# Order of the first transfers, angles and key projections at the start of a decoder-layer kernel

**Profile.** The page is one execution under the profiler, slowest core; times in us unless marked ns, Lnnn a source line. Parts: engine busy times, 40 slices in busy tenths (PEclk is TensorE's granted clock), DMA queues, the critical chain, the costliest instruction groups (busy, mean ns, idle before and its releaser), DMA issues.

```text
span 1758.5 us, 30813 instructions; the slowest of 8 cores (1743.8 to 1758.5 us)
## 1 busy us (share of the span) xinstructions
PE 1663.0 (95%) x10080; PEld 842.6 (48%) x10080; DVE 889.9 (51%) x1397; ACT 897.7 (51%) x1538; POOL 390.5 (22%) x526
## 2 busy tenths in 40 slices
PE   2999999899899999999999999999999999999999
PEld 1777744444454444353355464444444444444444
DVE  3788733258898969869589602233412111121121
ACT  3788633577788888787787374745210110101000
POOL 0244474411110112200001000025332221222100
PEclk9999999999999999999999999999999999999999
DMA  9655975679934240324401846336555456484582
GB/s 173 225 194 195 234 102 109 108 89 140 132 50 55 31 54 15 41 37 70 73 11 20 135 106 108 49 52 105 95 84 84 75 81 111 72 156 96 115 191 78
DMA packets 181608, 173.66 MB, mean 99 GB/s; under 512 B 24272, under 2 KB 166864, under 8 KB 176848
## 3 DMA queue, kind: packets, MB, share of 16 engines
q0 software_dynamic: 130416, 94.87, 38.7%
q1 hardware_dynamic: 46144, 67.36, 13.2%
q10 hardware_dynamic: 4896, 9.46, 1.5%
HBM read 248.17 MB, written 18.35 MB: 152 GB/s over the span
## 4 chain that ended last, share of the span: by engine, by line
PE 77%; DVE 9%; DMA 4%; issue 4%; ACT 4%; POOL 1%; DVEq 0%; ACTq 0%; POOLq 0%; SPq 0%
PE ps L375 45%; PE ps L1073 12%; PE ps L1158 4%; DVE junkb L1243 4%; PE ps L1282 3%; PE ps L1266 3%; PE ps L1268 3%; PE ps L1176 2%; DMA wkv<-w_in 2%; DMA wbr<-w_m 1%; DVE xs L608 1%; PE ps L462 1%; ACT relu L1191 1%; DVE bis L1242 1%; DVE bis L1245 1%
## 5 line engine op out<-in xcount | busy, mean ns | idle before, releaser
L1243 DVE TENSOR_SCALAR_CACHE_REDUCE junkb<-S,bis 128x512 uint8<-128x512 f32 (+7 forms) x160 | 417.0, 2606 | 0.2 <-issue 0.2
L375 PE MATMUL ps<-hT,wl 128*128 128x512 bf16 x1536 | 346.4, 380 | 2.8 <-DMA wbr<-w_m 2.8
L1073 PE MATMUL ps<-hT,wf 128*128 128x512 bf16 x1280 | 302.7, 383 | 4.8 <-SPq L364 2.9
L1191 ACT ACTIVATE relu<-ps 128x1024 bf16<-128x1024 f32 x288 | 279.0, 1021 | 53.5 <-PE ps L1158 52.3
L375 PEld LDWEIGHTS ps<-hT,wl 128*128 128x128 bf16 x1536 | 150.5, 98 | 184.9 <-issue 6.3
L1849 ACT ACTIVATE sg<-ps 128x512 f32<-128x512 f32 x64 | 38.2, 597 | 332.1 <-PE ps L375 332.1
L1073 PEld LDWEIGHTS ps<-hT,wf 128*128 128x128 bf16 x1280 | 115.3, 98 | 156.1 <-issue 38.2
L1876 DVE TENSOR_TENSOR sg<-ps,sg 128x512 f32<-128x512 f32 x64 | 44.3, 692 | 283.1 <-PE ps L375 280.1
L1300 ACT ACTIVATE P<-ps 128x512 bf16<-128x512 f32 x288 | 163.2, 602 | 12.1 <-PE ps L1268 1.2
L1158 PE MATMUL ps<-ikT,iqb 64*128 64x512 bf16 x576 | 98.7, 410 | 22.3 <-ACT relu L1191 9.8
L1282 PEld LDWEIGHTS ps<-Vt,P 128*128 128x128 bf16 x1152 | 86.5, 98 | 63.1 <-issue 3.2
(11 more groups left out here) (209 smaller groups left out, 2038.6 us busy)
## 6 DMA issues: line engine op xcount, KB each, us to landing
x<-xall SPq DMA_DIRECT2D x32, 1024.0 KB, 6.2
wl<-w_in POOLq DMA_DIRECT2D x14, 2048.0 KB, 19.7
wf<-w_in POOLq DMA_DIRECT2D x24, 1024.0 KB, 10.1
wq<-w_in POOLq DMA_DIRECT2D x4, 2048.0 KB, 24.5
wf<-w_mkv POOLq DMA_DIRECT2D x8, 1024.0 KB, 12.8
wl<-w_out POOLq DMA_DIRECT2D x4, 2048.0 KB, 19.6
xo<-xown SPq DMA_DIRECT2D x32, 256.0 KB, 7.8
y<-ot ACTq DMA_DIRECT2D x32, 256.0 KB, 4.7
```

The source lines that it names most:

```text
L375: i = e.matmul(self.bank(b)[:, 0:n], lhsT=lhs(k), rhs=rhs(k), start=(k == 0), stop=(k == kc - 1))
L1073: i = e.matmul(b, lhsT=w[:, k, wc:wc + 128], rhs=self.hT[:, k, hs], start=(k == 0), stop=(k == 15))
L1191: e.activation(out=self.relu_of(i, n), in_=self.psum[:, b0:b0 + 2, :], func=AF.Relu).then_inc(self.ACT.mark("relu", i, n), 1)
L1243: e.tensor_scalar(out=self.junkb[:, 0:nk], in0=Sv, scalar1=mid, scalar2=0.5 - TOPK, op0=ALU.is_ge, op1=ALU.add, accum_out=cnt).then_inc(DV ...
```

**Starting point.**

- median of 3 runs (lowest to highest): 1755.77 us (1755.13 to 1756.89)
- the profiled execution: 1760.07 us
- its span on the slowest core (core 3): 1758.5 us
- spans of the 8 cores: 1743.8 to 1758.5 us
- granted TensorE clock of the cores: 0.989 to 0.996
- TensorE busy, share of the span: 1663.0 us, 95%
- VectorE, ScalarE, GpSimd busy: 889.9, 897.7, 390.5 us

**Task.**

```python
def reference(x, mem, positions, norm_gain, w_in, ...):
    h = rms_norm(x, norm_gain[l])                     # x: 2 x 4096 x 2048
    proj = h @ w_in[l]                                # 2048 x 14928
    (a_u, a_v, a_z, b_q, b_k, b_v, b_z, i_q, i_k, i_w,
     m_q, m_z, g_a, g_b, g_m) = jnp.split(proj, SPLIT_OFFSETS, axis=-1)
    y_a = gmlp_branch(a_u, a_v, a_z, ...) @ w_branch_a[l]
    y_b = dsa_branch(b_q, b_k, b_v, b_z, i_q, i_k, i_w, positions, ...) @ w_branch_b[l]
    y_m = memory_branch(m_q, m_z, mem, ...) @ w_branch_m[l]
    merged = sigmoid(g_a) * y_a + sigmoid(g_b) * y_b + sigmoid(g_m) * y_m
    return x + merged @ w_out[l]

def dsa_branch(...):
    q = partial_rope(rms_norm(b_q, q_norm_gain), positions)
    k = partial_rope(rms_norm(b_k, k_norm_gain), positions)      # 2 heads of 128
    iq = partial_rope(i_q, positions)
    ik = partial_rope(layer_norm(i_k, ...), positions)           # one head of 64
    # indexer score -> 256 best keys of each query -> attention over them

def partial_rope(x, pos):                                        # first quarter of a head
    ang = pos[..., None] * inv_freq
    # rotate the pairs (x1, x2) by cos(ang), sin(ang)
```

**Modification.**

- SyncE: the third tile's rows wait for the value weights, and no longer for the indexer weights alone.
- GpSimd: the three weight loads are issued ahead of the identity matrix.
- VectorE: the angles are made ahead of the scaling of the first rows.
- ScalarE: the first square no longer waits for the constants; sine and cosine stand ahead of the first copy to `hT`; the third tile's square stands behind the first tile's keys, and those of tiles 3 and 4 stand together behind the copy of tile 2.
- TensorE: the transposes of tiles 0 and 1, the keys of both, then the values of both, then the transpose of tile 2; from tile 2 on the order is as before.

```diff
--- before.py
+++ after.py
@@ -425,8 +425,6 @@
         for t in range(32):
             if t == 2:
 
-                e.wait_ge(*self.WKV[1].at("ik"))
-            if t == 3:
                 e.wait_ge(*self.WKV[2].at("v"))
             if t >= 4:
                 e.wait_ge(*self.DVE.at("k", "xs", t - 4))
@@ -465,22 +463,32 @@
     def pe_kv(self, e):
         e.wait_ge(*self.DVE.at("const", "all"))
         self.pe_tr(e, 0)
-        for t in range(32):
+        self.pe_tr(e, 1)
+        e.wait_ge(*self.WKV[0].at("k"))
+        e.wait_ge(*self.WKV[1].at("ik"))
+        self.pe_k(e, 0)
+        self.pe_k(e, 1)
+        e.wait_ge(*self.WKV[2].at("v"))
+        self.pe_v(e, 0)
+        self.pe_v(e, 1)
+        self.pe_tr(e, 2)
+        for t in range(2, 32):
             if t + 1 < 32:
                 self.pe_tr(e, t + 1)
             if t % 4 == 3 and t >= 7:
                 self.pe_ktr(e, (t - 7) // 4)
-            if t == 0:
-                e.wait_ge(*self.WKV[0].at("k"))
-                e.wait_ge(*self.WKV[1].at("ik"))
-            e.wait_ge(*self.ACT.at("k", "hT", t))
-            e.wait_ge(*self.DVE.at("k", "hT", t))
-            h = self.h_of(t)
-            n = 336 if self.own(t) else 320
-            self.pe_proj(e, ("k", "k", t), (self.DVE, "k", "ikn", t), lambda k: h[:, k, :], lambda k: self.wkv[:, k, 0:n], n=n)
-            if t == 0:
-                e.wait_ge(*self.WKV[2].at("v"))
-            self.pe_proj(e, ("k", "v", t), (self.ACT, "k", "V", t), lambda k: h[:, k, :], lambda k: self.wkv[:, k, 336:592], n=256)
+            self.pe_k(e, t)
+            self.pe_v(e, t)
+
+    def pe_k(self, e, t):
+        e.wait_ge(*self.ACT.at("k", "hT", t))
+        e.wait_ge(*self.DVE.at("k", "hT", t))
+        h, n = self.h_of(t), 336 if self.own(t) else 320
+        self.pe_proj(e, ("k", "k", t), (self.DVE, "k", "ikn", t), lambda k: h[:, k, :], lambda k: self.wkv[:, k, 0:n], n=n)
+
+    def pe_v(self, e, t):
+        h = self.h_of(t)
+        self.pe_proj(e, ("k", "v", t), (self.ACT, "k", "V", t), lambda k: h[:, k, :], lambda k: self.wkv[:, k, 336:592], n=256)
 
     def pe_ktr(self, e, g):
         b, before = self.banks.take(("k", "ktr", g), (self.DVE, "k", "kT", g))
@@ -552,26 +560,35 @@
     def act_kv(self, e):
         e.dma_start(out=self.posi, in_=self.pos_d).then_inc(self.POS.mark("all"), 16)
         e.dma_start(out=self.gain, in_=self.gbc_d).then_inc(self.GAIN.mark("k"), 16)
+        self.act_sq(e, 0)
         e.wait_ge(*self.CONST.at("all"))
-        for t in range(2):
-            self.act_sq(e, t)
-            self.act_sd(e, t)
-        self.act_hT(e, 0)
+        self.act_sd(e, 0)
+        self.act_sq(e, 1)
+        self.act_sd(e, 1)
         for which, tab in ((0, self.sin24), (1, self.cos24)):
             e.wait_ge(*self.DVE.at("k", "ang", which))
             e.activation(out=tab, in_=self.trig[3 + which], func=AF.Sin).then_inc(self.ACT.mark("k", "trig", which), 1)
-        self.act_sq(e, 2)
-        self.act_sd(e, 2)
+        self.act_hT(e, 0)
         for t in range(33):
-            if t >= 1:
+            if t >= 2:
                 self.act_keys(e, t - 1)
             if t + 1 < 32:
                 self.act_hT(e, t + 1)
-            if t + 3 < 32:
+            if t == 1:
+                self.act_sq(e, 3)
+                self.act_sd(e, 3)
+            if 2 <= t < 29:
                 self.act_sq(e, t + 3)
                 self.act_sd(e, t + 3)
             if t >= 1:
                 self.act_ksd(e, t - 1)
+            if t == 0:
+                self.act_keys(e, 0)
+                self.act_sq(e, 2)
+                self.act_sd(e, 2)
+            if t == 1:
+                self.act_sq(e, 4)
+                self.act_sd(e, 4)
             if t % 4 == 3 and t >= 7:
                 self.act_ikT(e, (t - 7) // 4)
 
@@ -647,10 +664,10 @@
         e.tensor_copy(out=self.kT[:, :, g * 512:(g + 1) * 512], in_=pb.rearrange("p (h s) -> p h s", h=2)).then_inc(self.DVE.mark("k", "kT", g), 1)
 
     def dve_kv(self, e):
+        self.dve_trig(e)
         self.dve_xs(e, 0)
         self.dve_xs(e, 1)
         self.dve_hT(e, 0)
-        self.dve_trig(e)
         for t in range(33):
             if t + 1 < 32:
                 self.dve_hT(e, t + 1)
@@ -1954,8 +1971,8 @@
         self.dve_out(e)
 
     def gpsimd_program(self, e):
+        self.pool_wkv(e)
         self.pool_const(e)
-        self.pool_wkv(e)
         self.pool_kv(e)
         self.pool_q(e)
         self.stage_end(e, 1)
```

**Effect.** New time over old: 1.0041, so close to no change.

The kernel became slower: 1765.06 us (median of 9 runs) against 1758.17 us for the kernel before in the same rounds (also 9; the first three gave the 1755.77 us above). The ratio is 1.0041, with a 95% interval of 1.0028 to 1.0054, so 4.9 to 9.5 us. The forecast was 1754.2 us, with a range that ended at 1757.5.

The account below looks back on a forecast made before the run. The prediction took a chain of waits on transfers to bound the first 60 us, with TensorE idling. Weights 1 us sooner and 1 to 2 us less backlog, less some third-tile delay, gave -1.5 us: 1754.2 us, range 1750.5 to 1757.5.

Parts of the forecast that it names:

- The transfers: First 60 us: value weights at 35 to 37 us, not 39.2; third rows at about 42; fifth tile's rows at 49.5 to 51.
- The sum: Weights 1 us sooner, 1 to 2 us of TensorE's backlog gone, less some delay of the third tile: -1.5 us.
- The angles ahead of the first rows: Angle block of 7.9 us moved ahead: first scaled rows about 4 us later, first keys at 30 or 31 us, no cost.
- TensorE's backlog: Tile 1's keys fill TensorE's waiting, 2 to 4 us moved forward; 1 to 2 us gone when tiles four and five come.
- The handing on to the end: Stage 1 passes its -1.5 us on to the kernel's end, since TensorE is busy from then on.
- The strongest way to the other side: Third and fourth tiles' square, scaling and transposition start 4 us later, nothing makes it up: 1759.5 us; slower was given 0.06.

**Why the prediction was wrong.**

The forecast was 1.5 us faster, and the kernel became 0.41% slower (medians 1765.06 us against 1758.17 us in the same rounds). The cause is the two new orders, and mainly TensorE's: keys of the first two tiles, then their values, then the transposes of the third tile. With the orders of before put back on TensorE and ScalarE, and the late request of the third rows, the earlier angles and the earlier weights kept, the kernel took 0.9996 of the time before (0.9983 to 1.0010). With ScalarE's new order added to that it took 1.0019 (1.0007 to 1.0031), and with both 1.0041. TensorE's new order added to a kernel with only the earlier angles and weights took it from 1.0000 to 1.0045. "The distance" below is from the start of one tile's transposes on TensorE to that of another's, a median over the 8 cores in one profiled execution.

**The transfers: right but for one term.** I expected the value weights at 35 to 37 us and the third rows, asked for behind them, at about 42. On core 3 they came at 35.3 and 42.3 us (39.2 and 38.2 before). The sum had the weights asked for 1 us sooner; they were asked for 0.4 us sooner (4.00 against 4.42). I also said that the late request costs nothing at the fifth tile, because the same bytes stand in front of its rows. The late request alone left the time at 1.0000 of before (0.9988 to 1.0012), with the fifth transposes at 57.3 us against 58.1, although the third came 2.3 us later. In the mean of the 8 cores it did cost 1.4 us (0.8 to 2.0).

**The angles ahead of the first rows: right.** I expected VectorE's block of angles to delay the first scaled rows (by about 4 us; it was 2.7, 20.5 to 23.2), at no cost, since the value weights come later still. Together with the earlier weights, and nothing else, they left the time at 1.0000 of before (0.9987 to 1.0014).

**TensorE's backlog: the step that failed.** The prediction booked the second tile's keys, moved into the wait for the value weights, as 1 to 2 us won when the fourth and fifth tiles come. It was a loss of 3.5 us. With TensorE's order alone put back into the changed kernel, the distance from the third to the fifth transposes fell from 16.37 to 12.88 us and the time from 1.0041 to 1.0019 of before. The error is in what that work was. It was no backlog, for nothing waited for it: what sets the pace there is the chain of each tile through ScalarE and VectorE (square, scaling, transposes, copy), and the distance from the third to the fourth transposes is 7.81 us with either order of TensorE. In the old order the second tile's 5 to 6 us of matmuls ran beside that chain, between the third and the fourth transposes. With the late request TensorE is idle ahead of the third transposes, for the third rows, in either order (8.7 to 10.8 us over the cores in the new one, 9.4 to 11.7 in the old); done earlier, that work left a second idle stretch of 5.9 us behind them. The loss stands between the fourth and the fifth transposes, 8.56 us apart against 5.07, and has two parts:

- A PSUM bank. The kernel takes its banks in turn, and with the keys of both tiles first, the third tile's values get the bank of the second tile's keys. VectorE reads these only behind the scaling of the fifth rows, so the values wait, and the fifth transposes stand behind them. With that bank exchanged for the one of the first tile's values, 1.73 of the 3.5 us were gone. The Trainium skill, PSUM — Partial Sum Buffer, "Specifications (TRN2)", gives 8 banks per partition, and those are what the kernel has in rotation.
- The clock. In the first idle stretch the granted clock fell to 0.50, the lower of its two levels (1.2 GHz). In the old order the second tile's matmuls start at it, beside the chain, and the fourth transposes are back at 1.05 us; in the new one it stays at 0.50 from 45 to 60 us on core 3, so the chain itself meets it: the fourth tile's 16 transposes took 1.86 us instead of 1.05, and the third tile's keys and values, once the banks were exchanged and nothing stood between them, 5.38 instead of 4.08. The Trainium skill, TensorE: Matmul & The Clock Gate, "HAM oscillation — how this bites in real kernels", describes matmuls that start at half clock after each wait for a transfer; the trace agrees, with 1.86 us for the third transposes behind 9.9 us of waiting. Filling the idle stretches with matmuls whose results nobody reads took 0.99 us from the distance (1.2 on the four cores on which the clock then stayed full to the end); done on top of the exchanged banks it kept the clock full on all cores and took 1.23.

That makes 1.73 and 1.23 of the 3.49 us. The last 0.53 (13.41 us with both edits against 12.88 with TensorE's order of before) stands where the exchange put the wait for the second tile's keys: the fifth transposes themselves waited 0.99 us for them.

**ScalarE's order: left out of the sum.** The prediction did not price the square of the fourth rows, which ScalarE now does behind the copy of the third tile. That copy needs the third transposes, and ScalarE idled 4.09 us for them with the square behind it. The fourth square started 8.7 us after the third (42.34 and 51.01), where with the late request alone and the old order it started 4.5 us after (39.3 and 43.8). Between the third and the fourth transposes the new order costs 0.9 us (7.81 with it, 6.88 with both orders of before). By the mean span of the 8 cores, over 8 and 7 executions, it costs 2.3 us (1.4 to 3.2).

**The handing on to the end: right.** The fifth transposes came 6.9 us later after the change, the first transposes of the queries 6.9 us later, and the spans are 5.5 us longer in the median of the cores.

**The strongest way to the other side** was named as 1759.5 us: the chain of the third and fourth tiles starts 4 us later and nothing makes it up. The direction was right and the reason was not. The later start alone, by the late request, cost nothing on the slowest core; what the new orders put into the chain does.

What stays open is some 3 us. The orders explain 4.4 us from the third to the fifth transposes (16.37 us in the whole change, 11.95 with both orders of before), and the ratios of the two kernels differ by 0.45%, 7.9 us, though with an uncertainty of some 3 us. The third transposes also came at 48.6 us in the profile of the whole change and at 46.1 to 46.5 in the four later kernels that keep ScalarE's new order and the late request. The value weights landed about 1 us later in that one execution. The kernel with two banks exchanged has the same instructions up to there, in the same order, and its third transposes came at 46.3 us, which speaks for chance; one profile of each kernel cannot settle it.

**What to carry to other kernels.**

Before matmuls are moved into an idle stretch, ask what they did where they stood. Work that ran beside another engine's chain is no backlog; taken away it leaves a hole there, and here TensorE came out of the hole at half clock. When the order of results changes, write down again which PSUM bank each one inherits and who has to have read it: a rotation that was free of waits in one order is not in another. And two costs that end in the same wait are told apart only by removing both, one by one and together.

**What was not expected of the hardware.**

Holding TensorE busy with 64 unread matmuls of 512 columns kept the granted clock at 1.00 from 40 to 55 us on core 3, where it had been 0.50 to 0.62, and took the 16 transposes of the third and of the fourth tile from 1.86 to 1.05 us. Then the values of the third tile waited 2.73 us, and on four of the eight cores the clock had fallen again by the fifth transposes, which took 1.91 us on two of them. Yet the kernel with them took 1.0036 of the time before, against 1.0041 for the change without them, which the intervals do not tell apart. The lower clock stood in the records for 15 us and was worth 1.0 to 1.2 us between the third and the fifth transposes, because TensorE spent much of that time waiting for other engines (5.9 us of it between the third and the fourth transposes).
